# A hybrid decoder block on eight cores: projections by pairs of slots, early loads for the output stage, another order of attention slots

## The chip, the cores and the metric

The kernel runs on the 8 cores of one Trainium2 chip. Cores 0 to 3 sit on one die, cores 4 to 7 on the other. Each core has a TensorE (PE; its weight loads are shown as PEld), a VectorE (DVE), a ScalarE (ACT), a GpSimd (POOL) and a SyncE (SP, which here only issues DMAs). The metric is the device time of the slowest core in microseconds (us); smaller is better. The cores do not talk to each other: two cores share a batch element, and each owns 16 of its 32 blocks of 128 tokens.

## The reference, cut to what matters

```python
h = rms_norm(x, g_mix)                      # x: 4 x 4096 x 1024
z = h @ w_in                                # 1024 x 5192
u_conv, q, k, v, qi, ki, wi, gc, ga = split(z)
q, k, qi, ki = rope(q), rope(k), rope(qi), rope(ki)
g = u_conv[:512] * sigmoid(u_conv[512:])    # GLU, channels
c = causal_depthwise_conv(g, 31 taps) + b   # needs 30 tokens before the block
y_conv = silu(layer_norm(c)) @ w_conv_out
# for each query: index scores over all earlier keys, the 256 largest are kept
scores = sum_h relu(qi_h . ki) * wi_h
p = softmax(q . k / 8 where score is in the top 256 and causal)
y_attn = (p @ v) @ w_attn_out
m = sigmoid(gc) * y_conv + sigmoid(ga) * y_attn
x = x + m @ w_o
h2 = rms_norm(x); x = x + moe(h2)           # 4 groups: top 1; 4 experts each: top 2
out = rms_norm(x)
```

## The kernel before, in words

A core owns 16 blocks of 128 query tokens, called slots. The program has stages one after the other; at the end of each, every engine waits until the stage's results and stores are there (`phase_end`).

**Projection stage (A2).** For each slot: normalize 128 own rows and the 32 rows before them (the halo; ACT makes square sums, a square root and a scaled copy `hb`; DVE the reciprocal), transpose them on PE, scale them on DVE into `hTB` and `hThB`. Then PE does in this order: q, qi and wi projections (24 matmuls, `proj_pe`, L258), transposes of the rotated q and qi (L400), the GLU projections with separate matmuls for halo (32 columns, L408) and own tokens (128 columns, L411), the 31 taps of 4 channel chunks as 124 matmuls with diagonal matrices `Dg` (L420), sums for the layer norm (L428, L431), the gate projections gc and ga (L440, 128 matmuls), and the output projection of the convolution (L449). ACT and DVE work between: DVE rotates (`rope_dve`, L232 to L244), multiplies the GLU (L561), adds the bias (`csb`, L577), then makes variance, reciprocal and normalized values (L579 to L588); ACT takes the mean (L494), the root (L496), four SiLU (L499) and the gates' sigmoids (L510). Six PSUM banks go round by the list `USES`; PE may take a bank when the reader named there is done. The buffers of a slot are doubled. Before the first slot DVE makes the rope tables and the 124 diagonals (L537).

**Key stage (A1).** 32 blocks: k, v and ki of all 4096 tokens into SBUF.

**Attention stage (B).** `ORDER` lists in which order the slots are worked; slot number s has 256(s+1) keys, so I call s+1 its width. For one slot: `indexer` (PE scores, ACT ReLU L1050, PE weighted sums, ACT copy into a score buffer `sc`, L1041), `find_range` and 14 counting passes on DVE (L1107, L1122), whose thresholds POOL updates after each pass (L911 to L919), `mask` on DVE (L1134), transposes of the mask on PE with an eviction on ACT (L1061), `attention` (PE logits L1004 and L1008, ACT Exp L1070, PE values L1020), and `finalize` on DVE. PE and ACT run the list `stages`: the indexer of slot i+3, the attention of slot i, the mask of slot i+1. DVE runs in step t: the range of slot t, seven passes each of slots t-1 and t by turns, and the mask of slot t-1. There are three score buffers and one mask buffer `msk`. POOL also issues the DMAs that convert expert weights to bf16 in HBM, in between.

**Output stage (C0).** For each slot: attention output projection (L1265), times the gate `sga` (L1334), plus `mc` (L1338), output projection with `wo` (L1295), plus x (L1355), RMS norm, router logits. SP first loads `wo`, then `mc`, `sga` and x of slots 0 and 1, and later ones as buffers come free. POOL loads unit 0 of the expert weights (4 MB in 8 DMAs, `load_unit`) at once, and units 1 and 2 once `wo` has been used for 11 slots.

**Routing, then the expert stage (C).** They read the three-unit ring `wring` and end with the final norm.

## Time and profile before

| | |
|---|---|
| runs shown | 2005.39, 2017.54, 2022.80 us (median 2017.54) |
| profiled execution, its own time | 2010.02 us |
| its span, slowest core (core 3) | 2008.4 us; cores from 1992.0 us |
| busy, share of the span | PE 79%, DVE 62%, ACT 57%, PEld 52%, POOL 21% |
| mean granted TensorE clock | 0.912 to 0.918 on all cores |
| stages of core 3, from the trace | projections 0 to 642 us, keys to 812, attention to 1564, output to 1736, routing to 1765, experts to 2008 |

How to read it: the median of the three runs is 7.5 us above the time of the profiled execution, and the span covers all of that time but 1.6 us. Shares of busy time are averages over stages with different limits, so the sections below read single stages.

### The profile page before, as it was taken

What the parts mean: (1) busy time and instruction counts of PE and PEld (TensorE: products, weight loads), DVE (VectorE), ACT (ScalarE), POOL (GpSimd) and SP (SyncE); (2) the same over time, 40 slices, a digit from 0 to 9 for tenths busy, and PEclk for the clock granted to TensorE, in tenths of its full rate; (3) what the DMA queues carried; (4) which work ended last, traced back from release to release, by engine and by line L of the source; (5) the groups of instructions that cost most, each with busy time, mean ns of one, the idle gap of its engine ahead of it and who ended that gap; (6) DMA issues with size and microseconds to landing.
All of it is one profiled execution on the core that took longest, in us unless ns stands there. A gap on an engine that the chain in (4) does not pass through costs nothing.

```text
span 2008.4 us, 46189 instructions; the slowest of 8 cores (1992.0 to 2008.4 us)
## 1 busy us (share of the span) xinstructions
PE 1596.0 (79%) x16369; PEld 1038.9 (52%) x16369; DVE 1243.1 (62%) x2126; ACT 1135.4 (57%) x1723; POOL 412.0 (21%) x1065
## 2 busy tenths in 40 slices
PE   0788888888886899478858988888889586379998
PEld 0677788777775455122425534444556354244443
DVE  7343433434332799479999989899981264643237
ACT  1435445345433777478859888989868232213333
POOL 5000000000001000554333434343330001031124
PEclk9989989899898899789979999999989798679999
DMA  9511110201104342244333323336860789333446
GB/s 152 97 49 30 41 49 32 58 31 41 49 18 93 106 119 94 49 63 55 41 42 40 43 39 46 46 41 65 70 65 7 232 240 289 122 101 127 146 143 216
DMA packets 112093, 169.96 MB, mean 85 GB/s; under 512 B 22080, under 2 KB 73536, under 8 KB 111616
## 3 DMA queue, kind: packets, MB, share of 16 engines
q0 software_dynamic: 67840, 88.61, 25.1%
q1 hardware_dynamic: 44032, 78.40, 13.0%
q8 instruction: 139, 2.28, 0.5%
q14 instruction: 82, 0.67, 0.1%
HBM read 173.52 MB, written 62.39 MB: 117 GB/s over the span
## 4 chain that ended last, share of the span: by engine, by line
PE 45%; ACT 21%; DVE 13%; issue 11%; DMA 5%; POOL 2%; SPq 1%; DVEq 0%; ACTq 0%; another core or an unknown queue 0%; POOLq 0%
ACT s_Eb L1070 11%; PE bank L258 7%; PE bank L1610 7%; PE bank L440 5%; PE bank L411 4%; PE bank L973 4%; PE bank L1625 3%; PE bank L953 3%; DMA s_sgab<-sga_d 3%; ACT s_hb L1050 3%; DVE s_junk L1122 2%; PE bank L249 2%; ACT s_sc L1041 2%; ACT s_hb L461 1%; PE bank L420 1%
## 5 line engine op out<-in xcount | busy, mean ns | idle before, releaser
L1122 DVE TENSOR_SCALAR_CACHE_REDUCE s_junk<-s_sc,s_st 128x1024 uint8<-128x1024 f32 (+14 forms) x210 | 537.3, 2610 | 40.4 <-POOL s_st L914 30.8
L1070 ACT ACTIVATE s_Eb<-bank 128x1024 bf16<-128x1024 f32 x272 | 275.2, 1023 | 51.4 <-PE bank L1008 29.6
L1050 ACT ACTIVATE s_hb<-bank 128x1024 bf16<-128x1024 f32 (+1 forms) x288 | 267.6, 1036 | 29.7 <-PE bank L953 28.7
L1004 PE MATMUL bank<-s_Mb,s_ident 128*128 128x512 bf16 x544 | 209.4, 385 | 12.6 <-ACT s_sc L1041 9.9
L1008 PE MATMUL bank<-s_qTb,s_KT 128*128 128x256 bf16 x1088 | 210.9, 276 | 0.0
L973 PE MATMUL bank<-s_hb,s_sgd 128*128 128x512 bf16 (+1 forms) x576 | 184.1, 406 | 8.9 <-ACT s_hb L1050 7.4
L953 PE MATMUL bank<-s_kiT,s_qiTb 64*128 64x512 bf16 (+1 forms) x576 | 119.1, 410 | 53.7 <-ACT s_hb L1050 31.0
L1610 PE MATMUL bank<-s_wring,s_hTb 128*128 x608 | 143.7, 385 | 6.6 <-DVE s_hTb L254 5.0
L1008 PEld LDWEIGHTS bank<-s_qTb,s_KT 128*128 128x128 bf16 x1088 | 107.1, 98 | 70.9 <-issue 4.1
L953 PEld LDWEIGHTS bank<-s_kiT,s_qiTb 64*128 64x128 bf16 x576 | 33.4, 94 | 187.6 <-issue 187.4
L367 POOL DMA_DIRECT2D s_wA<-w_in x8 | 4.7, 589 | 600.0 <-PE bank L420 600.0
L1020 PE MATMUL bank<-s_V,s_Eb 128*128 128x66 bf16 x2176 | 113.4, 194 | 17.4 <-ACT s_Eb L1070 12.4
L249 PE MATMUL bank<-s_ident,s_hb 128*128 128x128 bf16 (+1 forms) x792 | 59.6, 221 | 84.6 <-ACT s_hb L465 58.2
L258 PE MATMUL bank<-s_wA,s_hTA 128*128 128x512 bf16 (+1 forms) x768 | 125.7, 321 | 0.0
L440 PE MATMUL bank<-s_hTB,s_wB 128*128 128x128 bf16 x2048 | 118.7, 221 | 0.0
L440 PEld LDWEIGHTS bank<-s_hTB,s_wB 128*128 128x128 bf16 x2048 | 117.6, 99 | 0.3
L911 POOL TENSOR_SCALAR s_st<-s_st,s_Dtab 128x1 f32<-128x1 f32 x210 | 69.0, 329 | 237.6 <-DVE s_junk L1122 234.8
L1020 PEld LDWEIGHTS bank<-s_V,s_Eb 128*128 128x128 bf16 x2176 | 103.6, 98 | 25.9 <-issue 19.9
L420 PE MATMUL bank<-s_gT,s_Dg 128*128 128x128 bf16 x1984 | 114.3, 219 | 0.0
L420 PEld LDWEIGHTS bank<-s_gT,s_Dg 128*128 128x128 bf16 x1984 | 112.3, 97 | 0.0
L411 PE MATMUL bank<-s_hTB,s_wB 128*128 128x128 bf16 x1024 | 100.4, 257 | 0.0
L1665 DVE SCALAR_TENSOR_TENSOR s_hid<-s_sgm,s_gwb,bank 128x256 bf16<-128x256 f32 x76 | 36.5, 480 | 103.1 <-ACT s_sgm L1641 103.1
(284 smaller groups left out, 2825.1 us busy)
## 6 DMA issues: line engine op xcount, KB each, us to landing
s_wring<-wbf_d POOLq DMA_DIRECT2D x48, 512.0 KB, 12.0
s_xtA<-x_full SPq DMA_DIRECT2D x32, 512.0 KB, 3.8
s_xtB<-x_own SPq DMA_DIRECT2D x16, 512.0 KB, 4.5
wbf_d<-w_gate POOLq DMA_DIRECT2D x32, 256.0 KB, 4.6
wbf_d<-w_up POOLq DMA_DIRECT2D x32, 256.0 KB, 4.5
wbf_d<-w_down POOLq DMA_DIRECT2D x16, 512.0 KB, 15.9
s_xob<-x_own SPq DMA_DIRECT2D x16, 512.0 KB, 5.7
x_d<-s_x1r SPq DMA_DIRECT2D x16, 512.0 KB, 6.7
```

The source lines that it names most:

```text
L258: ins = pe.matmul(pb[:, 0:ncols], hT[:, kc, :], w[:, kc, c0:c0 + ncols], start=(kc == 0), stop=(kc == 7))
L420: ins = pe.matmul(pcv[:, c, :], Dg[:, c * 31 + jj, :], gT[:, c, 2 + jj:2 + jj + 128], start=(jj == 0), stop=(jj == 30))
L440: ins = pe.matmul(pgv[:, m, :], wB[:, kc, col0:col0 + 128], hT[:, kc, :], start=(kc == 0), stop=(kc == 7))
L953: ins = pe.matmul(half(u, h)[:, 0:W], qiT2[j % 2][64 * h:64 * h + 64, pr * 128:(pr + 1) * 128], kiT[64 * h:64 * h + 64, c0:c0 + W], start= ...
L973: ins = pe.matmul(bank[2 + n % 2][:, 0:W], sgd2[j % 2][:, 2 * pr + h, :], A4[(4 * n + pr) % 4][:, h, 0:W], start=(pr == 0 and h == 0), sto ...
L1004: pe.matmul(pl[:, 0:512].rearrange("p (a b) -> p a b", a=4), ident[:], Mb[:, kb, :].unsqueeze(1).to_broadcast([128, 4, 128]), start=True, ...
L1008: ins = pe.matmul(pl[:, k * 256:(k + 1) * 256], KT[:, pr, kb * 128:(kb + 1) * 128], qTs[:, pr, :], start=False, stop=(k == 1))
L1020: ins = pe.matmul(pov[h // 4][:, h % 4, 0:66], E3[(block0[j] + kb) % 3][:, h, :], V[:, kb, h * 66:(h + 1) * 66], start=(kb == 0 and h % 4 ...
L1050: act.activation(A4[t % 4][:, :, 0:W], pair_ap(u, W), AF.Relu).then_inc(sg("b_evict"), 1)
L1070: act.activation(E3[(block0[j] + kb) % 3][:].rearrange("p (a b) c -> p a (b c)", a=2), pair_ap(u, 512), AF.Exp, scale=ATT_SCALE).then_inc( ...
L1122: dve.tensor_scalar(junk2[n % 2][:, 0:L], sc3[j % 3][:, 0:L], st[:, 4:5], 0.0, ALU.is_ge, ALU.add, accum_out=st[:, 5:6]).then_inc(sg("b_pa ...
L1610: ins = pe.matmul(bank[B_GU[n % 3]][:, 0:512], hT[:, kc, :], gw.chunk(kc), start=(kc == 0), stop=(kc == 7))
```

## The change

It has four parts.

1. The projection stage works on pairs of slots. One tile `hTB` holds, for each of 8 row chunks, 2 x 160 tokens (halo and own of both slots). The GLU matmuls take 320 columns at once, the taps, gates, layer norm sums and the convolution's output projection 256. q and qi stay one slot at a time. The order on PE is new (below), most tiles between engines are no longer doubled but hold a pair, and a pair's GLU, `csb`, `snT`, gates and outputs have one buffer. Square sums of a pair are taken by three ACT instructions, then one square root and one reciprocal for all three.
2. At the start, SP loads x before the small tables; DVE does the first pair's norm before the rope tables, and makes the diagonals within the first pair, after its GLU products; the taps wait for them by chunk.
3. `ORDER` of the attention stage becomes 1, 4, 9, 12, 15, 14, 13, 11, 10, 7, 6, 8, 5, 3, 2, 0.
4. Once the last mask is made, SP loads `wo` and slots 0 and 1 of `mc`, `sga` and x into the place of the score buffers, at the end of the attention stage. The output stage starts with loads for slots 2 and 3. Expert unit 0 goes to the ring's third place, unit 1 is loaded after 13 slots, unit 2 after all 16.

```diff
-            hTB = two("hTB", [128, 8, 128], BF16)
-            hThB = two("hThB", [128, 8, 32], BF16)
+            hTB = two("hTB", [128, 8, 2, 160], BF16)
...
+                def load(i):
+                    qsp.wait_ge(sg("a2_hb"), 3 * i)
...
+                    def glu(c):
+                        for h, col0 in (("b", WU + 512 + c * 128), ("a", WU + c * 128)):
+                            a2_bank_free(i, "u%d%s" % (c, h))
+                            for kc in range(8):
+                                ins = pe.matmul(a2_bank(i, "u%d%s" % (c, h))[:, 0:320], wB[:, kc, col0:col0 + 128],
+                                                hT[:, kc, :, :].rearrange("p a b -> p (a b)"), start=(kc == 0), stop=(kc == 7))
+                            ins.then_inc(sg("a2_pu"), 1)
...
+                    query(0)
+                    qpe.wait_ge(sg("a2_ld_wu"), 16 * 8)
+                    glu(0)
+                    glu(1)
+                    query(1)
+                    glu(2)
+                    glu(3)
+                    turned(0)
+                    taps(0)
+                    turned(1)
+                    taps(1)
+                    if i + 1 < NP:
+                        transposes(i + 1, 2)
+                    qpe.wait_ge(sg("a2_ld_wg"), 16 * 12)
+                    for g in range(4):
+                        gate(g)
...
+                    for g in range(4, 8):
+                        gate(g)
+                    qpe.wait_ge(sg("a2_snT"), i + 1)
...
-                ORDER = (1, 2, 4, 7, 11, 15, 5, 14, 6, 13, 8, 12, 9, 10, 3, 0)
+                ORDER = (1, 4, 9, 12, 15, 14, 13, 11, 10, 7, 6, 8, 5, 3, 2, 0)
...
+                    qsp.wait_ge(sg("b_msk"), group0[NS])
+                    for j in range(2):
+                        sp.dma_start(out=mcp[j][:].rearrange("p a b -> p (a b)"), in_=mc_d[j]).then_inc(sg("c0_ldp"), 16)
+                        sp.dma_start(out=sgap[j][:].rearrange("p a b -> p (a b)"), in_=sga_d[j]).then_inc(sg("c0_ldp"), 16)
+                        sp.dma_start(out=xop[j][:], in_=x_own[j * 128:(j + 1) * 128, :]).then_inc(sg("c0_ldp"), 16)
+                    qsp.wait_ge(sg("b_ldcvo"), 128)
+                    for half in range(2):
+                        sp.dma_start(out=wo[:, 4 * half:4 * half + 4, :], in_=wobf_d[:, 4 * half:4 * half + 4, :]).then_inc(sg("c0_ldwo"), 16)
...
                     load_unit(0)
-                    qpool.wait_ge(sg("c0_px"), 2 * 11)
-                    for n in (1, 2):
-                        load_unit(n)
+                    qpool.wait_ge(sg("c0_px"), 2 * 13)
+                    load_unit(1)
+                    qpool.wait_ge(sg("c0_px"), 2 * NS)
+                    load_unit(2)
```

On PE, one slot of the projection stage before (`hb` is normalized x, `hTB` and `hThB` its transposes, `wB` the weights, `gT` the GLU products, `snT` the normalized convolution):

```order
L258 MATMUL bank<-s_wB,s_hTB 128x512 x16
L258 MATMUL bank<-s_wB,s_hTB 128x8 x8
L400 MATMUL bank<-s_ident,s_qr 128x128 x4
L400 MATMUL bank<-s_ident,s_qir 128x128 x4
L408 MATMUL bank<-s_hThB,s_wB 128x32 x8
L411 MATMUL bank<-s_hTB,s_wB 128x128 x8
L420 MATMUL bank<-s_gT,s_Dg 128x128 x124
L428 MATMUL bank<-s_csb,s_ones 128x128 x4
L431 MATMUL bank<-s_csq,s_ones 128x128 x4
L440 MATMUL bank<-s_hTB,s_wB 128x128 x128
L449 MATMUL bank<-s_snT,s_wco 128x128 x32
```

The two rows L408 and L411 stand eight times each in a slot. A pair of slots on PE in the changed kernel:

```order
L448 MATMUL bank<-s_wB,s_hTB 128x8 x16
L259 MATMUL bank<-s_wB,s_hTB 128x512 x16
L417 MATMUL bank<-s_hTB,s_wB 128x320 x32
L259 MATMUL bank<-s_wB,s_hTB 128x512 x16
L417 MATMUL bank<-s_hTB,s_wB 128x320 x32
L410 MATMUL bank<-s_ident,s_qr 128x128 x4
L410 MATMUL bank<-s_ident,s_qir 128x128 x4
L427 MATMUL bank<-s_gT,s_Dg 128x256 x62
L436 MATMUL bank<-s_hTB,s_wB 128x256 x64
L472 MATMUL bank<-s_csb,s_ones 128x256 x4
L475 MATMUL bank<-s_csq,s_ones 128x256 x4
L484 MATMUL bank<-s_snT,s_wco 128x256 x32
```

The transposes of q and qi and the 62 taps stand there twice, the 64 gate matmuls once before and once after the sums. So GLU work now stands between the projections of q and their transposes, and gate work between the taps and the sums, and between the sums and L484.

DVE at the start of the stage, before (the program's first rows after the rope tables):

```order
L537 TENSOR_SCALAR s_Dg<-s_identf,s_wdw 128x128 x124
L526 RECIPROCAL s_rs<-s_rs 32x1
L526 RECIPROCAL s_rs<-s_rs 128x1
L254 TENSOR_TENSOR s_hThB<-bank,s_gmix 128x256
L254 TENSOR_TENSOR s_hTB<-bank,s_gmix 128x1024
```

DVE at the end of the first pair's first half in the changed kernel:

```order
L609 TENSOR_TENSOR s_gT<-bank,s_sgl 128x320 x2
L567 RECIPROCAL s_rs<-s_rs 128x3
L627 TENSOR_SCALAR s_Dg<-s_identf,s_wdw 128x128 x124
L634 COPY s_rt_pi<-s_pif 128x16
L187 CAST s_rt_pf<-s_rt_pi 128x16
```

The diagonals moved from before the first reciprocal to behind the last GLU product of the first pair.

## Rows read from the trace of the kernel before

**Rows 1.** Windows of the span: busy time of each engine, granted clock, DMA share

```profile
core 3: us, PE busy (x) PEld busy (x) DVE busy (x) ACT busy (x) POOL busy (x), PEclk, DMA share, GB/s
0.00:60.00 60.00, 1.76 (x25) 1.40 (x26) 39.05 (x154) 13.38 (x20) 25.18 (x50) 1.00 1.01 154
134.00:642.00 508.00, 425.71 (x6650) 390.55 (x6648) 196.00 (x442) 231.51 (x419) 8.46 (x16) 0.93 0.16 43
858.00:1547.00 689.00, 582.98 (x4997) 303.82 (x4998) 610.48 (x541) 578.03 (x660) 263.48 (x798) 0.92 0.42 48
1564.00:1584.00 20.00, 4.41 (x40) 4.03 (x40) 0.22 (x1) 1.19 (x2) 4.95 (x10) 0.59 0.89 262
1659.00:1719.00 60.00, 38.01 (x339) 26.51 (x336) 26.37 (x42) 15.27 (x26) 8.34 (x16) 0.83 0.98 312
1822.00:2002.00 180.00, 175.19 (x900) 82.72 (x897) 78.04 (x136) 66.52 (x178) 47.24 (x57) 1.00 0.47 160
```

**Rows 2.** Timeline of one slot, PE: start, length, line, count, idle before

```profile
475.43 7.14 PE L420 MATMUL bank<-s_gT,s_Dg 128*128 128x128 bf16 x124
484.46 1.13 PE L428 MATMUL bank<-s_csb,s_ones 128*128 128x128 f32 x8 [1.89 <-DVE s_csb L577]
...
486.32 7.31 PE L440 MATMUL bank<-s_hTB,s_wB 128*128 128x128 bf16 x128
...
496.24 3.80 PE L258 MATMUL bank<-s_wB,s_hTB 128*128 128x512 bf16 x24
501.12 0.38 PE L400 MATMUL bank<-s_ident,s_qr 128*128 128x128 bf16 x4 [1.08 <-DVE s_qr L239]
504.11 0.38 PE L400 MATMUL bank<-s_ident,s_qir 128*128 128x128 bf16 x4 [2.60 <-DVE s_qir L244]
...
508.41 0.61 PE L411 MATMUL bank<-s_hTB,s_wB 128*128 128x128 bf16 x8
```

**Rows 3.** Timeline of the same slot, ACT and DVE, behind the sums

```profile
486.58 0.28 ACT L494 ACTIVATE s_mean<-bank 128x128 f32<-128x128 f32 x1 [1.54 <-PE bank L431]
...
488.15 0.95 DVE L584 RECIPROCAL s_rstd<-s_rstd 128x128 f32<-128x128 f32 x1 [0.50 <-ACT s_rstd L496]
...
490.52 1.28 ACT L499 ACT_TABLE_LOAD   x1 [2.48 <-DVE s_nrm L588]
491.82 1.65 ACT L499 ACTIVATE s_snT<-s_nrm,s_lnb,s_lng 128x128 bf16<-128x128 f32 x4
```

**Rows 4.** Timeline of the first 60 us: rope tables begin, diagonals, first normalized rows

```profile
7.72 0.17 DVE L186 CAST s_rt_pf<-s_rt_pi 128x16 f32<-128x16 int32 x1 [7.72 <-DMA s_rt_iv<-invf]
...
24.33 24.37 DVE L537 TENSOR_SCALAR s_Dg<-s_identf,s_wdw 128x128 bf16<-128x128 f32 x124
...
48.85 1.15 ACT L465 ACTIVATE s_hb<-s_xhB,s_rs 32x1024 bf16<-32x1024 f32 x1 [21.11 <-DVE s_rs L526]
```

**Rows 5.** Groups of instructions in the attention stage: busy, mean ns, idle before

```profile
L1122 DVE TENSOR_SCALAR_CACHE_REDUCE s_junk<-s_sc,s_st 128x4096 uint8<-128x4096 f32 x14 | 62.7, 4476 | 0.4 <-DVE s_sc L1113 0.3
...
L1107 DVE TENSOR_REDUCE s_gmx<-s_sc 128x256 f32<-128x3328 f32 x1 | 3.6, 3621 | 8.0 <-ACT s_sc L1041 8.0
```

**Rows 6.** The same stage, ACT groups

```profile
L1070 ACT ACTIVATE s_Eb<-bank 128x1024 bf16<-128x1024 f32 x272 | 275.2, 1023 | 51.4 <-PE bank L1008 29.6 <-PE bank L1020 1.2
L1050 ACT ACTIVATE s_hb<-bank 128x1024 bf16<-128x1024 f32 (+1 forms) x288 | 267.6, 1036 | 29.7 <-PE bank L953 28.7
```

**Rows 7.** DVE timeline, the masks that end two steps (widths 15 and 7)

```profile
1182.93 2.63 DVE L1134 TENSOR_SCALAR s_msk<-s_sc,s_st 128x1024 bf16<-128x1024 f32 x4
...
1242.06 1.31 DVE L1134 TENSOR_SCALAR s_msk<-s_sc,s_st 128x1024 bf16<-128x1024 f32 x2
```

**Rows 8.** DVE timeline of the output stage: gate products of slots 0, 10 and 15

```profile
1583.78 1.29 DVE L1334 TENSOR_TENSOR s_x<-bank,s_sgab 128x512 f32<-128x512 f32 x2 [20.36 <-DMA s_sgab<-sga_d]
...
1658.20 1.29 DVE L1334 TENSOR_TENSOR s_x<-bank,s_sgab 128x512 f32<-128x512 f32 x2
...
1717.20 1.29 DVE L1334 TENSOR_TENSOR s_x<-bank,s_sgab 128x512 f32<-128x512 f32 x2 [2.24 <-DMA s_sgab<-sga_d]
```

More of the change, by code:

```diff
@@ L24 @@
 WRING = 131040
+PRE = 148096
 TABLES = 221152
@@ L326, in a2_sp @@
             def a2_sp():
+                sp.dma_start(out=xh[:], in_=x_halo[0:64, :]).then_inc(sg("a2_xh"), 16)
+                for k in range(2):
+                    sp.dma_start(out=xt2[k][:], in_=x_own[k * 128:(k + 1) * 128, :]).then_inc(sg("a2_x%d" % k), 16)
                 rope_tables_sp("a2_", rt, pos_own)
@@ new lines, in a2_pe @@
+                    qpe.wait_ge(sg("a2_csb"), 2 * i + 2)
+                    for c in range(4):
+                        pe.matmul(pst[:, 0:256], ones[:], csb[:, c, :], start=(c == 0), stop=(c == 3))
+                    qpe.wait_ge(sg("a2_csq"), i + 1)
+                    for c in range(4):
+                        ins = pe.matmul(pst[:, 256:512], ones[:], csq[:, c, :], start=(c == 0), stop=(c == 3))
+                    ins.then_inc(sg("a2_pst"), 1)
+                    for g in range(4, 8):
+                        gate(g)
@@ L497, in a2_act @@
-                    qact.wait_ge(sg("a2_nrm"), j + 1)
+                        act.activation(sgl[c % 2][:], a2_bank(i, "u%db" % c)[:, 0:320], AF.Sigmoid).then_inc(sg("a2_sgl"), 1)
+                    turned(i, 0)
+                    if i + 2 < NP:
+                        pre(i + 2)
+                    turned(i, 1)
+                    qact.wait_ge(sg("a2_csb"), 2 * i + 2)
+                    act.activation(csq[:], csb[:], AF.Square).then_inc(sg("a2_csq"), 1)
+                    gates(i, range(4))
@@ L571, in a2_dve @@
                         rope_full = rope_tables_steps("a2_", rt, NS, 2 + 2 * half)
-                    for _ in range(2):
+                    for _ in range(3):
                         next(rope_full, None)
-                    qdve.wait_ge(sg("a2_pc"), j + 1)
-                    csb, mean, msq, rstd = csb2[p], mean2[p], msq2[p], rstd2[p]
-                    pcv = a2_bank(j, "c")[:, 0:512].rearrange("p (a b) -> p a b", a=4)
-                    dve.tensor_tensor(csb[:], pcv, bdw[:].unsqueeze(2).to_broadcast([128, 4, 128]), ALU.add).then_inc(sg("a2_csb"), 1)
@@ L578, in a2_dve @@
-                    qdve.wait_ge(sg("a2_mean"), j + 1)
+                    for b in range(2):
+                        qdve.wait_ge(sg("a2_pc"), 2 * i + b + 1)
+                        if b == 0:
+                            qdve.wait_ge(sg("a2_snT"), i)
+                        dve.tensor_tensor(csb[:, 2 * b:2 * b + 2, :], a2_bank(i, "c%d" % b)[:, 0:512].rearrange("p (a b) -> p a b", a=2),
+                                          bdw[:, 2 * b:2 * b + 2].unsqueeze(2).to_broadcast([128, 2, 256]), ALU.add).then_inc(sg("a2_csb"), 1)
@@ L1206, in c0_sp @@
                 def c0_sp():
-                    for half in range(2):
-                        sp.dma_start(out=wo[:, 4 * half:4 * half + 4, :], in_=wobf_d[:, 4 * half:4 * half + 4, :]).then_inc(sg("c0_ldwo"), 16)
                     sp.dma_start(out=iota[:], in_=iota_d).then_inc(sg("c0_ldc"), 16)
```

481 lines of the change are left out of this document (255 added, 226 removed), and 5 rows, old and new, of the table USES.

## The prediction, on record before the changed kernel was run

> **What bounds the kernel now.** I read the windows of the span first, then the timeline of one slot of the projection stage, then groups, timelines and waits of the two later stages that the change touches. All sums below are made against the profiled execution (2010.02 us, of which the span is 2008.4); the median of the runs is 7.5 us above it, and I add that at the end.
>
> The projection stage takes 642 us. Its first 60 us are nearly empty on PE (1.8 us busy) [rows 1]: DVE makes 124 diagonals for 24.4 us, and ACT idles 21.1 us for a reciprocal queued behind them [rows 4]. After that PE sets the pace: from 134 to 642 us, which is 14 slots of 36.3 us, PE is busy 426 of 508 us at a mean granted clock of 0.93, a mix of 2.4 and 1.2 GHz [rows 1]. Within a slot PE stops 1.1 us for the rotated q, 2.6 us for the rotated qi, and 1.9 us for `csb` [rows 2]: 5.6 us idle. The full-clock work of a slot is then about 29 us and half-clock stretches behind the gaps cost the rest, 1.7 us.
>
> In the attention stage DVE (610 of 689 us) and ACT (578) are both close to full between the first and the last mask [rows 1], and neither is full alone: they wait for each other step by step. In the output stage the first 20 us pass at a DMA share of 0.89 with 4.4 us of PE work [rows 1], because the first gate product waits 20.4 us for `sga` [rows 8].
>
> **Part 1, pairs, at full clock.** The prices come from trains of matmuls in one slot: 57.6 ns for 128 columns (124 in 7.14 us), about 216 ns for 512 (24 in 3.80 us, of which 8 tiny ones take some 0.3) [rows 2]. A straight line between them gives 110 ns for 256 columns and 137 ns for 320. Pair after the change: 16 small wi matmuls 0.7; q and qi 32 x 0.216 = 6.9; GLU 64 x 0.137 = 8.8; transposes of x 1.2 and of q and qi 0.9; taps 124 x 0.110 = 13.6; gates 128 x 0.110 = 14.1; sums 3.8 (twice 1.9, from 484.46 to 486.32); last projection 32 x 0.110 = 3.5. Sum 53.5 us. Two slots before: 2 x 29 = 58.
>
> The gaps: GLU matmuls for two chunks (4.4 us) and q and qi of the second slot (3.5) now stand between q and its transposes, so DVE's rotation is covered: from the end of q (496.2 + 1.8) to the transposes of qi (504.1) it took 6 us for a slot [rows 2]. DVE needs 2 (scaling) + 2 x 6 + 4 x 0.5 (GLU products) = 16 us where PE needs 17.5. Four gate matmul groups (7.0 us) cover `csb` and its square. Behind the sums, though, one chain is longer than its cover: a slot needed 7.2 us from the sums (486.3) to the last SiLU (493.5), and its 7.3 us of gates were just long enough [rows 2, 3]. For 256 columns the reciprocal adds 0.95 (twice 0.95), mean, square and variance 0.4, the last multiply 0.5, four SiLU 0.4, and as the gates' sigmoids now stand between, the square root loads its table too, 1.28 [rows 3]; the subtraction leaves the path (-0.7). That is 10.1 us against 7.0 of gates: 3.1 us idle per pair. Half-clock time behind it I take as before for one stop, 1.7 to 3.4 us, and 1 us for small handovers. Pair: 53.5 + 3.1 + 2.4 + 1 = 60 us against 72.6. ACT was busy 231.5 of the 508 us [rows 1], half of PE's share, and is no bound; its normalization of a later pair (six passes of 1.1 us [rows 4], a table load, some 9 us) stands between the two evictions of transposed q, whose banks PE wants only after the second taps, 7 us later.
>
> **Part 2, the head.** x lands first, so the first rows are transposed near 20 us; rope tables take DVE 17 us (7.7 to 24.3 [rows 4]), the second pair's norm follows on ACT, and q can start near 48 (before, near 61: 12 us behind the first normalized rows). DVE reaches the diagonals at 66 and paces the taps (4 x 6.1 us), the last chunk ends near 97; gates, sums, chain and last projection take 25 more. First pair done at about 122 us where two slots were done at 134. Stage end: 122 + 7 x 60 = 542 against 642: **-100 us**. Bounds: at 57 us a pair and a head of 119, -124; at 66 us a pair and a head of 128, -52.
>
> **Part 3, the order.** With widths n (units of 256 keys) a DVE step costs 14 counts; one of width 16 takes 4.48 us [rows 5], so about 0.28 n each. With range, mask and `finalize` I get D = 2.15 n(t-1) + 2.23 n(t) + 3.2. PE and ACT need, by 272 Exp of 1.02, 288 ReLU (267.6 us busy) [rows 6] and 72 copies of 0.6 for 136 widths, S = 2.3 n(t+1) + 2.1 n(t-2) + 0.25 n(t-1) + 4. The step from the mask of width 15 to that of width 7 (59.1 us between starts) [rows 7] has D = 51 for widths 15 and 7 and is followed by a wait of 8.0 us for scores [rows 5]; S = 2.3 x 9 + 2.1 x 15 + 6 = 58. Summed over the 15 steps, the larger of D and S gives 709 us where the stage took 689 [rows 1], since a step can lend to the next. The new order gives 666, as big steps meet big steps (67 and 63, 71 and 68, 67 and 69) instead of 51 and 68, then 65 and 38: -43. D alone falls only from 624 to 619: -5. Half of the lent time is in the old number already, so I take the middle, -24, and +2 for a wider second indexer before the first mask: **-22 us**, ends -41 and -3.
>
> **Part 4, the output stage.** Slots 0 and 1 and `wo` (4 MB) load during the last 12 to 16 us of attention, when DMA is idle. Unit 0 (4 MB) and slots 2 and 3 (2 MB) then share the queues with nothing urgent: slot 2's gate product is due 20 us in. So slot 0's product comes 5.5 us into the stage, not 19.8: -14. Slots 0 to 10 go at (1658.2 - 1583.8) / 10 = 7.4 us, slots 10 to 15 at (1717.2 - 1658.2) / 5 = 11.8 [rows 8], at a DMA share of 0.98 [rows 1], because units 1 and 2 load there. Half of that traffic moves behind the stage: of 5 x 4.4 = 22 us half comes back, -11. The last stores of x and `hn` now stand beside unit 2, and the end of the stage waits for them: +2. Unit 2 is used two expert rounds later, so its lateness costs nothing; with that cover gone it would cost 20 us. **-23 us**, ends -32 and -6. The moved SP loads wait for the last mask behind nothing that anyone else needs.
>
> **Sum.** -100 - 22 - 23 = -145: the profiled execution at 1865, the median at 2017.5 - 145 = 1872.5, say **1872 us**.
>
> A rule that would price the change otherwise: the Trainium skill, page "TensorE: Matmul & The Clock Gate", section "Back-to-back issue gap", gives about 81 ns per matmul at 128 columns in a stream with weight loads. By that the 568 matmuls of 128 columns in two slots would take 46 us and not 33, and pairs could win some 13 us more each. The trace does not agree: its train runs at 57.6 ns [rows 2].
>
> **The rivals.**
> - A (0.14): a pair takes 66 us or more, because a single buffer or DVE's fixed queue holds PE (`gT`, `csb` and the GLU products of the second half come only 0.1 to 0.5 us before PE asks). For it: those margins are thin. Against it: none of them is long. -52 in place of -100: 1920 us.
> - B (0.13): the new order brings nothing, since large steps put both engines at 65 to 70 us and leave no slack to lend: 0 instead of -22, 1894 us. For it: ACT and DVE are full at once. Against it: the 8 us wait for scores in an alternating step.
> - C (0.07): the change does not do what part 4 says: unit 0 and slots 2 and 3 take the place of the removed loads, and PE stops again for `sga`. -6 for -23: 1889 us.
> - D (0.03): in the denser projection stage PE gets less clock. At 0.83, the lowest clock of a busy window read [rows 1], 53.5 us become 64.5; less the 2.4 counted for half clock that is 8.6 more a pair, 69 in all, 1941 us. Against it, the densest window, 175 busy of 180 us, has a granted clock of 1.00, that is 2.4 GHz [rows 1]. The Trainium skill, same page, section "Part 1: The HAM clock gate", says that three or more cores of a die in dense matmuls are held to 13/16 of the clock; by that rule, the trace does not agree.
> - E (0.03), on the other side: pairs do not overlap at all. The single buffers make PE wait for DVE's two rotations (12 us), the 10.1 us chain and ACT's 9 us norm in turn: 53.5 + 31 = 84.5 us a pair, 8 x (84.5 - 72.6) = 95 us lost, less 45 won elsewhere: 2068 us. It decides from 78 us a pair on (45 / 8 above 72.6). Against it: PE's order puts other matmuls into each of these waits.
>
> **How the numbers follow.** My forecast has 0.60. Its own range, with the ends of the parts not all at once, is 1845 to 1900. B and C lie inside it, A's 1920 at its edge. The range of 8 in 10 goes from 1838 to 1918. A measurement of this kernel tells about 1% from no change, 20 us. Only E and some of D with other losses reach past that: faster by over 1% 0.95, within 1% 0.03, slower 0.02.
>
> **What would show it.** Right: the projection stage ends near 542 us with one PE gap of about 3 us a pair, before the last projection, and none before the transposes of q; `Dg` rows stand at about 66 to 92 us; first to last mask takes about 665 us; the first gate product of the output stage comes within 6 us of its start, and only slots 13 to 15 go slower than 7.4 us. Wrong: gaps of PE before taps or GLU matmuls, DVE waits for `sc` in the wide steps, a first gate product that waits for a DMA, or expert matmuls that wait for unit 2.

## The result, and the profile after

| | before | changed |
|---|---|---|
| median of the runs shown | 2011.5 us (4 runs) | 1851.7 us (4 runs, 1841.8 to 1858.7) |
| ratio of the times | | 0.920, 95% interval 0.913 to 0.927 |
| span of the profiled execution, slowest core | 2008.4 us (core 3) | 1854.6 us (core 7) |
| mean span of the eight cores | 1998.5 | 1840.3 |
| mean granted TensorE clock | 0.912 to 0.918 | 0.930 to 0.937 |

The forecast was 1872 us with a range from 1838 to 1918. The changed kernel came 20 us under it. In some executions of most kernels here, the one before too, the cores of one die run at a lower clock; the ratios and intervals leave these out, the medians further down (that of e10_spaced above all) do not, and e5_late_loads was profiled in one, so that its mean span is too high. The stages, read from the trace (in brackets what the prediction had):

| stage, us | slowest core before, changed | difference | mean of 8 cores |
|---|---|---|---|
| projections | 641.2, 528.3 | -112.9 (-100) | -112.2 |
| keys | 165.7, 163.3 | -2.4 (0) | -2.4 |
| attention: to the first mask | 51.0, 57.4 | +6.4 (+2) | +3.6 |
| first to last mask | 688.7, 677.5 | -11.2 (-24) | -17.6 |
| last mask to the end | 16.8, 16.1 | -0.7 (0) | -1.5 |
| output stage | 171.9, 141.1 | -30.8 (-23) | -30.1 |
| routing and experts | 273.1, 270.9 | -2.2 (0) | +2.1 |
| sum | | -153.8 (-145) | -158.2 |

Windows of the changed kernel (columns as in [rows 1]): the pairs, the masks, and the output stage's first 20 us and its slots 10 to 15.

```profile
core 7: us, PE busy (x) PEld busy (x) DVE busy (x) ACT busy (x) POOL busy (x), PEclk, DMA share, GB/s
128.00:528.00 400.00, 376.65 (x3117) 297.39 (x3114) 184.44 (x358) 169.88 (x266) 8.47 (x16) 0.98 0.18 50
749.00:1427.00 678.00, 577.77 (x4978) 304.56 (x4979) 606.17 (x543) 566.17 (x647) 264.08 (x798) 0.92 0.40 49
1443.00:1463.00 20.00, 17.52 (x144) 13.03 (x144) 8.33 (x12) 6.01 (x9) 4.95 (x10) 0.74 0.92 312
1519.00:1567.00 48.00, 33.25 (x343) 21.05 (x341) 26.45 (x43) 16.12 (x27) 4.17 (x8) 0.99 0.95 291
```

Against [rows 1]: PE is now busy 94% of the projection stage's steady part (84% before) at a clock of 0.98 (0.93), with 7.8 matmul records per us in place of 13.1. The first 20 us of the output stage hold 17.5 us of PE work where there were 4.4.

**One pair**, timeline of PE (start, length, line, count, idle before). Everything from the transposes of x to the gates runs without a stop; there is one gap, before the last projection:

```profile
341.17 1.89 PE L475 MATMUL bank<-s_csq,s_ones 128*128 128x256 f32 x8
342.90 7.15 PE L436 MATMUL bank<-s_hTB,s_wB 128*128 128x256 bf16 x64
353.27 3.71 PE L484 MATMUL bank<-s_snT,s_wco 128*128 128x256 bf16 x32 [3.22 <-ACT s_snT L552]
356.91 0.96 PE L250 MATMUL bank<-s_ident,s_hb 64*128 64x64 bf16 x16
```

The chain that this gap waits for, on ACT and DVE; answers to [rows 3]:

```profile
344.67 1.28 ACT L549 ACT_TABLE_LOAD   x1 [1.13 <-DVE s_rstd L650]
345.97 0.42 ACT L549 ACTIVATE s_rstd<-s_rstd 128x256 f32<-128x256 f32 x1
...
346.48 1.75 DVE L655 RECIPROCAL s_rstd<-s_rstd 128x256 f32<-128x256 f32 x1 [0.76 <-ACT s_rstd L549]
348.34 1.23 DVE L657 TENSOR_TENSOR s_csb<-s_csb,s_rstd 128x1024 f32<-128x1024 f32 x1
...
349.64 1.28 ACT L552 ACT_TABLE_LOAD   x1 [3.26 <-DVE s_csb L657]
350.94 2.07 ACT L552 ACTIVATE s_snT<-s_csb,s_lnb,s_lng 128x256 bf16<-128x256 f32 x4
```

From the end of the sums (342.9) to the last SiLU (353.0) it is 10.1 us; the four gates cover 7.0. The two table loads stand inside it, each behind a wait for DVE.

**The head.** q starts at 46.6 us; the diagonals, which pace the first taps, come at 70.8 (PE and DVE timelines):

```profile
46.55 5.80 PE L259 MATMUL bank<-s_wB,s_hTB 128*128 128x512 bf16 x16
...
70.78 24.38 DVE L627 TENSOR_SCALAR s_Dg<-s_identf,s_wdw 128x128 bf16<-128x128 f32 x124
```

**The output stage's gate products** of slots 0, 10 and 15; answers to [rows 8]. The attention stage ends at 1442.6, so slot 0 comes 4.4 us into the stage and waits for PE, no longer for `sga`; slot 15 still waits 6.35 us for it:

```profile
1446.99 0.69 DVE L1421 TENSOR_TENSOR s_x<-bank,s_sgap 128x512 f32<-128x512 f32 x1 [4.39 <-PE bank L1348]
...
1519.32 1.29 DVE L1421 TENSOR_TENSOR s_x<-bank,s_sgab 128x512 f32<-128x512 f32 x2
...
1566.16 1.29 DVE L1421 TENSOR_TENSOR s_x<-bank,s_sgab 128x512 f32<-128x512 f32 x2 [6.35 <-DMA s_sgab<-sga_d]
```

**The attention stage is where the forecast's gain is missing.** Steps from mask to mask are the same on all eight cores to 0.1 us, except for those that end with the masks of widths 7 (0.7 us of spread), 1 (3.7) and 4. The step of width 4 takes 42.6, 30.3, 41.0, 27.0, 23.1, 37.7, 24.2 and 41.0 us on cores 0 to 7. It spans the attention of width 9 (18 Exp), whose length is 39.0, 28.0, 37.9, 24.4, 19.7, 31.3, 21.6 and 34.8 us. Core 0, PE timeline:

```profile
1362.16 0.38 PE L1092 MATMUL bank<-s_qTb,s_KT 128*128 128x256 bf16 x2
1379.69 0.60 PE L1104 MATMUL bank<-s_V,s_Eb 128*128 128x66 bf16 x8 [17.14 <-issue]
```

The DMA view of core 0 in this gap, 1362.5 to 1379.6 us (queue: packets, MB, share of 16 engines; issues: KB each, median us to landing), and behind the dots the same conversion in a calmer stretch, 1230 to 1300 us:

```profile
q0 software_dynamic: 1500, 1.49, 103.8%
...
wbf_d<-w_down POOLq DMA_DIRECT2D x2, 512.0 KB, 42.0
...
wbf_d<-w_down POOLq DMA_DIRECT2D x1, 512.0 KB, 13.2
```

For 17.1 us PE waits for none of its operands, while the queues are full with weight conversions, which POOL issues after every second counting pass (`convert`). The last 16 of 80 are the `w_down` ones, of 512 KB in packets under 2 KB. A short step issues seven conversions, as many as a long one, in less time.

The trace also shows what ends the stop: a packet of 16 KB on the queue of kind "instruction". Core 0, DMA view of 1362.5 to 1377.4 us, and behind the dots of 1377.4 to 1378.5 us; PE goes on at 1379.69:

```profile
q0 software_dynamic: 1331, 1.32, 105.0%
...
q0 software_dynamic: 77, 0.08, 84.7%
q8 instruction: 1, 0.02, 5.5%
```

This holds for every such stop. Over all cores of the thirteen profiles, PE has 104 stops of over 1 us in the attention stage that are put down to "issue" (13 of them here), and each ends 0.7 to 1.7 us after such a packet has landed, though a core gets one only every 16 to 18 us. Chance does not do that: PE had run out of instructions.

### The profile page after: what moved, and what is told of

Its sections match the earlier page's. It is cut to its first block, busy times and chain, and to the rows that moved or that the text cites. A ratio compares the mean times of both kernels' runs of the same rounds, so it can differ in the third digit from the quotient of the medians.

```text
span 1854.6 us, 37524 instructions; the slowest of 8 cores (1829.8 to 1854.6 us)
## 1 busy us (share of the span) xinstructions
PE 1545.7 (83%) x12369; PEld 932.9 (50%) x12369; DVE 1232.1 (66%) x2031; ACT 1074.6 (58%) x1559; POOL 409.7 (22%) x1065
## 4 chain that ended last, share of the span: by engine, by line
PE 46%; ACT 17%; DVE 16%; issue 14%; DMA 4%; POOL 1%; DVEq 0%; SPq 0%; ACTq 0%; another core or an unknown queue 0%; POOLq 0%
ACT s_Eb L1154 8%; PE bank L1699 7%; PE bank L259 5%; PE bank L427 5%; DVE s_junk L1206 4%; PE bank L417 4%; PE bank L1714 4%; PE bank L436 3%; PE bank L1057 3%; PE bank L484 2%; PE bank L1037 2%; DMA s_sgab<-sga_d 2%; PE bank L1088 2%; PE bank L1092 2%; ACT s_hb L1134 2%
## 5 line engine op out<-in xcount | busy, mean ns | idle before, releaser
L1206 DVE TENSOR_SCALAR_CACHE_REDUCE s_junk<-s_sc,s_st 128x768 uint8<-128x768 f32 (+14 forms) x210 | 537.3, 2609 | 43.9 <-POOL s_st L998 35.3
L1134 ACT ACTIVATE s_hb<-bank 128x1024 bf16<-128x1024 f32 (+1 forms) x288 | 267.6, 1036 | 31.9 <-PE bank L1037 30.8
L1104 PE MATMUL bank<-s_V,s_Eb 128*128 128x66 bf16 x2176 | 113.7, 194 | 24.4 <-ACT s_Eb L1154 12.5
L427 PE MATMUL bank<-s_gT,s_Dg 128*128 128x256 bf16 x992 | 115.9, 277 | 17.0 <-DVE s_Dg L627 17.0
L1104 PEld LDWEIGHTS bank<-s_V,s_Eb 128*128 128x128 bf16 x2176 | 103.9, 98 | 33.1 <-issue 26.9
L436 PE MATMUL bank<-s_hTB,s_wB 128*128 128x256 bf16 x1024 | 114.4, 273 | 0.0
L427 PEld LDWEIGHTS bank<-s_gT,s_Dg 128*128 128x128 bf16 x992 | 96.4, 98 | 33.0 <-issue 17.8
L436 PEld LDWEIGHTS bank<-s_hTB,s_wB 128*128 128x128 bf16 x1024 | 99.9, 98 | 12.4
L259 PEld LDWEIGHTS bank<-s_wA,s_hTA 128*128 128x128 bf16 x768 | 61.1, 99 | 62.0 <-issue 2.8
```

The source lines that it names most:

```text
L259: ins = pe.matmul(pb[:, 0:ncols], hT[:, kc, :], w[:, kc, c0:c0 + ncols], start=(kc == 0), stop=(kc == 7))
L427: ins = pe.matmul(a2_bank(i, "c%d" % b)[:, (c % 2) * 256:(c % 2) * 256 + 256], Dg[:, c * 31 + jj, :], gT[:, c, :, 2 + jj:2 + jj + 128], st ...
L436: ins = pe.matmul(a2_bank(i, "g%d" % g)[:, m * 256:(m + 1) * 256], wB[:, kc, col0:col0 + 128], hT[:, kc, :, 32:160], start=(kc == 0), stop ...
L1104: ins = pe.matmul(pov[h // 4][:, h % 4, 0:66], E3[(block0[j] + kb) % 3][:, h, :], V[:, kb, h * 66:(h + 1) * 66], start=(kb == 0 and h % 4 ...
L1134: act.activation(A4[t % 4][:, :, 0:W], pair_ap(u, W), AF.Relu).then_inc(sg("b_evict"), 1)
L1206: dve.tensor_scalar(junk2[n % 2][:, 0:L], sc3[j % 3][:, 0:L], st[:, 4:5], 0.0, ALU.is_ge, ALU.add, accum_out=st[:, 5:6]).then_inc(sg("b_pa ...
```

## The experiments

Each is an edit of the changed kernel. Times are medians; the ratio is to the kernel before on the same chip, with its 95% interval; the stage columns are means of the eight cores from the trace.

| run | us | ratio | projections | first to last mask | output stage | mean span |
|---|---|---|---|---|---|---|
| changed kernel | 1851.7 | 0.920 (0.913 to 0.927) | 528.1 | 668.3 | 138.5 | 1840.3 |
| e1_old_order | 1863.0 | 0.928 (0.924 to 0.931) | 527.5 | 682.2 | 141.6 | 1855.6 |
| e2_conv_dense | 1855.3 | 0.923 (0.919 to 0.926) | 527.8 | 667.6 | 140.2 | 1838.7 |
| e10_spaced | 1875.3 | 0.917 (0.913 to 0.920) | 528.0 | 654.8 | 140.6 | 1831.1 |
| e11_old_order_spaced | 1867.3 | 0.931 (0.929 to 0.933) | 528.5 | 683.7 | 140.0 | 1856.5 |
| e8_split | 1824.7 | 0.907 (0.903 to 0.911) | 503.3 | 663.1 | 140.0 | 1811.3 |
| e4b_tables | 1820.8 | 0.906 (0.904 to 0.909) | 499.9 | 667.3 | 140.8 | 1812.5 |
| e6_narrow | 1859.5 | 0.926 (0.923 to 0.929) | 535.7 | 658.8 | 140.9 | 1838.7 |
| e5_late_loads | 1872.1 | 0.932 (0.930 to 0.934) | 528.3 | 667.7 | 159.9 | 1875.5 |
| e12_units_late | 1839.6 | 0.918 (0.916 to 0.920) | 528.3 | 667.5 | 129.1 | 1830.6 |
| c1_best | 1801.9 | 0.899 (0.897 to 0.901) | 488.9 | 656.4 | 139.7 | 1788.9 |
| c2_all | 1805.6 | 0.894 (0.891 to 0.898) | 497.6 | 656.0 | 129.9 | 1793.8 |

By the ratio alone, e1_old_order, e2_conv_dense, e10_spaced, e6_narrow and e12_units_late are not told apart from the changed kernel, as their intervals overlap with its own; what they show stands in the stage columns and in the lines. Between the first and the last mask the kernels with the changed kernel's attention stage differ by chance, too: 658.8 to 668.3 us in six profiles, 665.5 on average. The pile-up just shown is not the same in each execution.

### The order, and what hid its gain

**Old order, all else as changed (e1_old_order).**

```diff
-                ORDER = (1, 4, 9, 12, 15, 14, 13, 11, 10, 7, 6, 8, 5, 3, 2, 0)
+                ORDER = (1, 2, 4, 7, 11, 15, 5, 14, 6, 13, 8, 12, 9, 10, 3, 0)
```

> The changed kernel with the attention order of the kernel before; all else as changed. By the prediction's sum the order is worth 24 us between the first and the last mask (2 of them given back before the first mask), so this kernel would be 22 us slower than the changed one. By the stage times of the two traces (first to last mask 688.7 us before, 677.5 after; end of keys to first mask 51.0 before, 57.4 after) the order is worth 11.2 less 6.4, so it would be about 5 us slower, first to last mask near 689. Rival: the attention stage was slowed by something else of the change, and with the old order its first to last mask takes clearly more than 689 us.

Between the masks it took 13.9 us more on the mean core, and the stretch ahead of the first mask 3.7 less. So the order is worth about 11 us as the kernel stands, or 14 against the average of six profiles: more than the slowest core's 5, a half to two thirds of the forecast. The changed kernel's slowest core was simply one of the four with a long step.

**Conversions after every pass (e2_conv_dense).**

```diff
-                            if t >= 3 and n % 2 == 1 and n_conv < 80:
+                            if t >= 3 and n_conv < 80:
```

> The changed kernel with one weight-conversion DMA issued after every counting pass from the fourth step on, not after every second one, so that all 80 are issued in the wide steps. Theory: the late small steps are longer than the formula because seven conversions per step, the last 16 of 0.5 MB in small packets, fill the DMA queues there (share 0.97 to 1.02 from 1327 to 1400 us) and hold slot 11's attention to 34.8 us where some 20 would do; with the conversions gone from them the steps of widths 11, 10, 7 and 6 lose 10 to 15 us in all, and first to last mask goes from 677 to about 664. Rival 1: the small steps are slow by the latency of the threshold chain and by the hand-over between score and count, and the time stays within 3 us. Rival 2: two conversions in a row hold GpSimd's thresholds or the loads of the wide steps, which grow by more than the late ones lose: first to last mask above 680.

Neither theory: the time did not move, but the stall did. The attention of width 9 took 19.6 to 19.7 us on all cores, as it should; now those of widths 15 and 14 were stretched, from 33.1 and 30.9 us to up to 46.0 and 43.0. Core 7, PE timeline, then the conversions of 1060 to 1160 us in its DMA view:

```profile
1097.83 0.37 PE L1092 MATMUL bank<-s_qTb,s_KT 128*128 128x256 bf16 x1 [6.07 <-issue]
```

```profile
wbf_d<-w_down POOLq DMA_DIRECT2D x16, 512.0 KB, 33.6
```

The steps of widths 9 and 6 fell by 1.3 and 2.3 us and that of width 4 to between 24.3 and 27.4; those of widths 8 and 7 grew by about as much in all, from 38.3 to between 43.4 and 46.3 us and from 48.8 to between 52.1 and 53.0. The stall follows the `w_down` conversions, not the slot.

**Conversions spaced by size (e10_spaced).**

```diff
-                            if t >= 3 and n % 2 == 1 and n_conv < 80:
+                            if t >= 3 and n_conv < 80 and (n_conv < 64 or n % 4 == 1):
```

> The changed kernel with the weight-conversion DMAs spaced by size: the 64 of 256 KB one after every counting pass from the fourth step on, the 16 of 512 KB (w_down) only after every fourth pass. Theory: the stop of slot 11's attention (17.1 us of PE on core 0, put down to issue, at a DMA share of 0.99) belongs to the w_down conversions, which take 42 us there where one alone takes 13.2, and follows them (issued densely they stretch the attention of slots 5 and 6 instead). At every fourth pass one is asked for every 9 to 20 us, the queues stay below a share of 0.7 and nothing stops: the step of width 4 takes 23 us on every core instead of 23 to 43, first to last mask is 655 to 661 on all cores (mean 668 and worst 677.5 in the changed kernel), 8 us less on the mean core and about 15 on the slowest. Rival: the stop comes from the place in the program (slot 11, a code page) and not from the conversions: the step of width 4 keeps its spread from 23 to 43 us and the time stays within 3 us of the changed kernel.

As the theory had it: width 9's attention takes 19.7 us on all eight cores, the step of width 4 from 24.5 to 28.3, first to last mask from 652.7 to 659.7, and PE has no stop of over 1 us for want of instructions. The mean is 13.5 us under the changed kernel's profile; the three profiles with spaced conversions (654.8, 656.4, 656.0) lie 10 us under the average of the six without, where 8 was expected. Core 0, DMA view of 1160 to 1400 us, then a window of it (columns as above): the conversions land in 9.0 us, at a DMA share of 0.40.

```profile
wbf_d<-w_down POOLq DMA_DIRECT2D x10, 512.0 KB, 9.0
```

```profile
1200.00:1300.00 100.00, 89.20 (x849) 50.65 (x847) 85.64 (x89) 87.46 (x98) 40.28 (x133) 0.95 0.40 46
```

**Old order with spaced conversions (e11_old_order_spaced).** Both edits above.

> The changed kernel with the attention order of the kernel before and the conversions spaced by size as in the run before (which, with the new order, took 654.8 us from first to last mask on the mean core and 1831.1 us of span). It prices the order without the pile-up of conversions. Theory: the order itself is worth what the prediction's middle said, 24 us between the masks, less the 3.7 that the wider second indexer costs ahead of the first mask; the pile-up had hidden 10 of it: first to last mask here 675 to 680, 20 us slower in all. Rival: the old order had lost as much to the conversions as the new one (its step of width 11 took 36 to 47 us), so spacing helps it by the same 13 us: first to last mask near 669, 10 to 11 us slower in all.

Spacing does nothing in all for the old order (682.2 and 683.7 us): it takes 2.2 us from the step of width 11, but the denser conversions of 256 KB make that of width 5 3.3 us longer (35.1 and 38.4 on every core), a price that the new order does not pay. Side by side the new order is worth 28.9 us between the masks, less 4.0 ahead of the first mask and plus 2.3 behind the last: 27 us for the stage, 25 in the mean span. Without those 3.3 it is 25.6 between the masks. The rival is out. The order is worth what the forecast took for it; it also gathers its short steps at the end, where the big conversions were, and that gave about 10 us of it back.

### The pairs

**Width against cover (e6_narrow).** Same schedule, each wide matmul as two narrow ones.

```diff
-                            for jj in range(31):
-                                ins = pe.matmul(... [:, (c % 2) * 256:(c % 2) * 256 + 256], Dg[:, c * 31 + jj, :],
-                                                gT[:, c, :, 2 + jj:2 + jj + 128], ...)
+                            for s in range(2):
+                                for jj in range(31):
+                                    o = (c % 2) * 256 + 128 * s
+                                    ins = pe.matmul(... [:, o:o + 128], Dg[:, c * 31 + jj, :],
+                                                    gT[:, c, s, 2 + jj:2 + jj + 128], ...)
```

> The changed kernel with the pairs' schedule as it is but each wide matmul split in two: taps, gates and the last projection 128 columns twice, GLU 160 columns twice, all for the first slot of the pair and then the second. It separates what the pairs win by width from what they win by covering waits. Theory, from rows of the kernel before: 57.6 ns at 128 columns makes taps 14.3, gates 14.7, last projection 3.7 us per pair against 14.0, 14.3 and 3.6 measured at 256; GLU at 160 about 70 ns, 9.0 against 9.0: 1 us more per pair, stage end 528 to about 536. The width brings little and the covered waits nearly all. Rival (the Trainium skill, TensorE: Matmul & The Clock Gate, Back-to-back issue gap, 81 ns at 128 columns): 568 narrow matmuls cost some 13 us more per pair, stage end near 630.

The stage ends at 535.7 us on the mean core, 7.6 later. So of the 112 us that the stage gained, this width is 8. The rest can be read from the traces, stops of PE apart and the remaining time weighted by the granted clock. A pair of slots in the middle of the stage had 11.3 us of stops, 56.0 of work at full clock and 5.0 lost at half clock before; in the changed kernel 3.2, 52.9 and mostly 1.7; here 3.1, 53.8 and 1.7. So covered waits are worth 8.1 us a pair and the clock 3.3. Work fell by 3.1, of which this run gives back 0.9: it still has halo and own tokens of a slot in one GLU matmul, where the kernel before had two (L408 and L411). The first pair ends 7.7 us earlier on the slowest core, 135.5 and 127.8. PE timeline of the narrow kernel, taps and gates:

```profile
329.01 7.14 PE L430 MATMUL bank<-s_gT,s_Dg 128*128 128x128 bf16 x124
...
336.43 7.31 PE L441 MATMUL bank<-s_hTB,s_wB 128*128 128x128 bf16 x128
```

That is 57.6 ns for 128 columns, as in [rows 2]; the wide taps take 6.98 for 62. The Trainium skill ("TensorE: Matmul & The Clock Gate", section "Back-to-back issue gap") has about 81 ns per matmul for such a stream; by an estimate from that figure the end would stand near 630, and the trace does not agree.

**Table loads early (e4b_tables).**

```diff
                     act.activation(mean[:], a2_bank(i, "st")[:, 0:256], AF.Copy, scale=1.0 / 512).then_inc(sg("a2_mean"), 1)
+                    act.activation(dum[:, 0:1], lnb[:, 0:1], AF.Sqrt, scale=0.0)
...
                     act.activation(rstd[:], rstd[:], AF.Sqrt, bias=EPS, scale=1.0).then_inc(sg("a2_std"), 1)
+                    act.activation(dum[:, 1:2], lnb[:, 0:1], AF.Silu, scale=0.0)
```

> The changed kernel with two activations of one column in the chain behind the sums of a pair: a square root right after the mean's copy and a SiLU right after the standard deviation, so that ACT loads these two tables (1.28 us each) while DVE works and not behind its own waits. Theory: the one gap of PE per pair (3.2 us before the last projection) is this chain, longer than the four gates that cover it; both loads leave it and the gap falls to about 0.9 us, 2.3 us in each of 8 pairs, 18 us in all, projection stage end 528 to about 510. The kernel with two gates ahead of the sums and six behind reached 504 with a gap of 1.5 us, for the same chain. Rival: the small activations and their own dependence stand in the chain as long as the loads did: stage end within 4 us of 528.

The gap fell to 1.10 us, as forecast, and a pair went from 57.8 to 54.1 us: 2.1 from the gap, and 1.6 that had been half-clock time behind it (the granted clock in the pairs is now 1.00, not 0.98). 28 us in all, more than the 18 expected, since that second part had not been counted.

```profile
336.67 3.71 PE L485 MATMUL bank<-s_snT,s_wco 128*128 128x256 bf16 x32 [1.10 <-ACT s_snT L555]
```

**Two gates ahead of the sums, six behind (e8_split).**

```diff
-                    for g in range(4):
+                    for g in range(2):
                         gate(g)
...
-                    for g in range(4, 8):
+                    for g in range(2, 8):
                         gate(g)
```

(the same in `USES` and in ACT's `gates`)

> The changed kernel with the eight gates of a pair split two ahead of the sums and six behind them, in place of four and four (10.6 us of gate matmuls behind the sums, against a chain of 10.1). Theory: the gap before the last projection goes (3.2 to under 0.5 us), and two gates (3.5 us) still just cover csb and its square, so at most 1 us of wait comes before the sums: 18 to 25 us less in all, stage end 503 to 510. Rival: the stop moves ahead of the sums, as csb, its square and DVE's work take more than 3.5 us, and ACT evicts six gates only behind the SiLU, which stops PE for banks: within 5 us of the changed kernel, or slower.

A pair took 54.5 us. No wait came ahead of the sums, but 1.53 us stayed before the last projection, and its releaser is new: not the SiLU but the first gate's sigmoid behind it, whose bank that projection needs.

```profile
337.57 3.65 PE L484 MATMUL bank<-s_snT,s_wco 128*128 128x256 bf16 x32 [1.53 <-ACT s_sgc L521]
```

### The output stage

**Early loads undone (e5_late_loads).** `wo` and slots 0 and 1 are loaded at the start of `c0_sp`, the rest as changed.

> The changed kernel, but wo and the inputs of output slots 0 and 1 are loaded at the start of the output stage, beside unit 0, and not over the dead scores at the end of attention; the later units stay as changed. Theory: the first gate product comes at 16 to 21 us instead of 4.5, and the stage is 12 to 16 us longer; the 12 us that slots 10 to 15 gained stay. Rival: the early loads only move the wait, the stage is bound by unit 0 and slots 2 and 3, and it is within 4 us of the changed kernel's 141.

The first gate product came 22 to 29 us into the stage and the stage took 21.4 us longer on the mean core, more than expected. (The output stage was alike on both dies: 155 to 165 us.) One reason is the edit itself: here slot 0 waits for all six loads of both slots (DVE timeline of core 7, with x the last to land), where the kernel before waited for its own `sga`. Like for like, against the kernel before, the early loads are worth 15 us (19.4 to 4.5 on the mean core).

```profile
1442.60 1.29 DVE L1419 TENSOR_TENSOR s_x<-bank,s_sgap 128x512 f32<-128x512 f32 x2 [22.14 <-DMA s_xop<-x_own]
```

**Both later units behind the stage (e12_units_late).**

```diff
-                    qpool.wait_ge(sg("c0_px"), 2 * 13)
-                    load_unit(1)
                     qpool.wait_ge(sg("c0_px"), 2 * NS)
+                    load_unit(1)
                     load_unit(2)
```

> The changed kernel with expert unit 1, as unit 2, loaded only behind the last product with wo, not from the thirteenth on. Theory: slots 13 to 15 are slow only by that unit's 4 MB beside the slots' own loads; with it gone slots 10 to 15 go at 7.4 us like the others, 38 us where 46 were taken, and the output stage is some 8 us shorter; unit 1 is first needed in the expert stage, 45 us behind, and costs nothing there. Rival: the last slots are slow by the latency of the pipeline's end, or unit 1 now arrives late together with unit 2 and the gathers of the experts, and the expert stage loses more than the 8 us.

Slots 10 to 15 took 36.9 us in place of 46.0 (7.4 each, where slots 0 to 10 take 7.0), the stage 9.4 less, and the expert stage kept its length (240.4 us, and 239.7 in the changed kernel, on the mean core). Slot 15's product now waits 1.25 us:

```profile
1546.32 1.29 DVE L1420 TENSOR_TENSOR s_x<-bank,s_sgab 128x512 f32<-128x512 f32 x2 [1.25 <-DMA s_sgab<-sga_d]
```

The old times of both units could not be tried, as the third unit's place in the ring is now that of `wo`.

### Together

**Split gates, early tables, spaced conversions (c1_best).**

> Three edits together on the changed kernel: two gates ahead of the sums and six behind, both table loads moved by tiny activations, conversions spaced by size. Theory: the gap of 1.5 us that the split left belongs to the same ACT chain and goes with the tables; a pair takes 53 us, stage end 493 to 497; attention as in the spaced run, 655 us between the masks: mean span 1840 - 33 - 13.5 = 1794, about 45 us under the changed kernel, ratio to the kernel before near 0.897. Rival: with six gates behind the sums the stop moves ahead of the sums (csb and its square need more than two gates' 3.5 us) and the stage end stays at 500.

A pair takes 52.8 us with no gap, better than expected (stage end 488.9). PE timeline, gates and last projection:

```profile
319.27 10.64 PE L437 MATMUL bank<-s_hTB,s_wB 128*128 128x256 bf16 x96
329.75 3.66 PE L485 MATMUL bank<-s_snT,s_wco 128*128 128x256 bf16 x32
```

**And the late units (c2_all).**

> The changed kernel with all four edits: gates split two and six, tables early, conversions spaced by size, and both later expert units behind the last product with wo. Theory: the gains lie in different stages and add: the mean span of the kernel with the first three (1788.9 us) less the 9.7 us that the late units brought alone, 1779; median near 1792, ratio to the kernel before about 0.894. Rival: the gains do not add, as the slots' own loads or the skew of the cores takes the last edit's share, and it stays within 4 us of the three edits' 1802.

The ratio is the lowest of all, 0.894, where 0.894 was expected, but its interval just touches that of the three edits (0.899), and the two ran on different chips: that the fourth edit adds its 9 us is likely, not shown. The output stage has its 9.8 us. On the cores whose pairs took 52.8 us the expert stage lost 3 to 12 us, which the late units alone had not cost. On cores 2 and 3 that is the clock: it stood at 0.81 from 1719 us nearly to the end. On core 7 PE stopped 8.0 us for nothing that the profile shows, not 1.4; for the other cores the cause stays open. The profiled execution also showed a clock in the projection stage that no other profile had, told below.

## Why the prediction was right, and which terms were off

The profiled execution took 1856.2 us where the sum had 1865; the other 12 of the 20 us that the median lay under the forecast are its place among the runs: 7.5 us above the profiled one were added, and it came 4.5 below. The nearness is in part luck: projections and output stage came 12.9 and 7.8 us under their terms, the order's term 16.5 over.

**Bound.** Right: the projection stage was bound by short waits and the clock behind them, and pairs covered all but one of them. (The split of a slot before was a little off: 28.0 us at full clock and 2.5 lost at half clock, not 29 and 1.7.)

**A pair: 60 us forecast, 57.2 measured.** The c1_best kernel has no gap and takes 52.8 us, so the full-clock work of 53.5 was 0.7 too high. The gap was 3.1 forecast and 3.2 measured, in the place named. What was over-sized are the two terms without a price of their own: half-clock time, 2.4 taken, is 57.8 - 52.8 - 3.2 = 1.8, and 1 us for handovers was nothing. (57.8 is a pair of the middle; the mean of seven is 57.2.) Seven pairs came 19.5 us under the forecast.

**The head: 122 forecast, 127.8 measured.** q started at 46.6 as said (48), but DVE came to the diagonals at 70.8, not 66. The step that failed is the count of DVE's work between q and the diagonals. It is not all of the 5.8 us, though: on cores 1, 3 and 4 the diagonals began at 69.1 to 69.8 and the pair ended at 122.8 to 123.5. Core 3 took 3.6 us for the last 31 taps and 3.7 for the last projection, core 7 5.2 and 5.3, as half-clock time fell on them there.

**The order: -22 forecast, -5.5 on the slowest core, -15.5 on the mean core.** The step that failed is not the sum of D and S. With the pile-up gone it is -25.6 between the masks (-28.9 with what spacing costs the old order) where -24 was taken. That 24 was the middle of two ends, -43 and -5, and not worked out, so that it fits so well is luck. What failed is that only DVE, ACT and PE were in that sum: POOL's conversions, a fixed seven per step, were not counted as something that the order moves. In the order before, the long step of width 11 (36 to 43 us on its eight cores) had already shown the same spread. The 2 us for the second indexer was 3.6 to 4.

**The output stage: -23 forecast, -30.8 measured.** First product -16.0 (-14 forecast), slots 0 to 10 -2.1 (nothing forecast), slots 10 to 15 -12.2 (-11). The +2 for the last stores beside unit 2 did not come: last product to the end took 18.1 and 17.5 us. Half of the units' traffic was left in the stage, and e12_units_late priced it at 9.

**The rivals.** A (66 us a pair): no gap before GLU or taps was in the trace, but for the first pair's wait for the diagonals. B (the order brings nothing): on the slowest core nearly so, for another reason than the one given; the steps of widths 13, 16 and 15 did take 65 to 69 us, as B said, and yet the order gains 25 us with the conversions spaced. C (part 4 does not do it): slot 0 waited for PE alone; the waits of DVE for later `sga` that are left sum to 15 us, 6.35 of them at slot 15. E (no overlap): the work that covers the waits was there. D (less clock): not in the changed kernel, but see below.

## What to carry to other kernels

Ask of a reordering what rides along at a fixed rate per step: a background transfer that fits beside long steps fills the queues in short ones, and what stops then can be an engine that needs none of that data. Look for it first by laying the same step of all cores side by side; equal work with unequal length was contention here. In a chain between engines, a table load behind a wait is on the path, and a tiny operation of the same function issued ahead of that wait takes it off; count with each gap the half-clock time that follows it, 1.6 to 1.8 us for one of 3.2 here.

## What the hardware showed that was not expected

**PE ran out of instructions** for up to 17.1 us while the DMA queues were full, and did not once they were not (19.7 us for width 9 on all cores). The packets of kind "instruction" behind the 104 stops show that its next instructions came late. That they were late because they queued behind the conversions fits, as the stops are gone with the spacing (none over 1 us in e10_spaced, one of 1.4 to 1.9 us in each of the other three kernels with it), but no trace shows when such a packet was asked for.

**A clock of 0.81.** In c2_all's profiled execution cores 0 and 1 ran pairs at 63.4 us where the other six took 52.8. Windows of core 0 and core 5, the same 54 us:

```profile
core 0: us, PE busy (x) PEld busy (x) DVE busy (x) ACT busy (x) POOL busy (x), PEclk, DMA share, GB/s
124.00:178.00 54.00, 54.00 (x382) 39.69 (x381) 24.68 (x51) 18.43 (x31) 0.00 (x0) 0.81 0.16 55
...
core 5: us, PE busy (x) PEld busy (x) DVE busy (x) ACT busy (x) POOL busy (x), PEclk, DMA share, GB/s
124.00:178.00 54.00, 54.00 (x463) 43.17 (x461) 28.87 (x58) 27.76 (x45) 0.00 (x0) 1.00 0.18 59
```

And core 2, a window of its expert stage (columns as above):

```profile
1720.00:1775.00 55.00, 54.65 (x208) 22.78 (x209) 34.42 (x53) 17.59 (x39) 21.38 (x22) 0.81 0.61 198
```

PE is busy all the time on cores 0 and 5. After two pairs and some of a third core 0 was back at 1.00 with the same work. The c1_best kernel has the same projection stage, and all eight of its cores stayed at 52.8 us. The Trainium skill ("TensorE: Matmul & The Clock Gate", section "Part 1: The HAM clock gate") has 13/16 of the clock for a die once three of its cores are dense; the level agrees with 0.81, but cores 2 and 3 of the same die kept 52.8 us a pair in this execution, and fell to 0.81 only in the expert stage, when cores 0 and 1 were at 1.00. No other profile here shows this level on any core. So rival D was not wrong as a mechanism: it costs 10.6 us a pair where it comes, here some 31 us on each of two cores (first pair 8, the next three 23). Whether a denser kernel meets it more often is not shown.
